# An mLSTM mixer's outputs with tokens on partitions, normed there and turned back

## The diff under test

It works in the mLSTM mixer alone. The two gate rows are split into fp32r high and low parts and broadcast over the partitions as 512-column fp32r products, with a mask added by a further product; ScalarE takes their exponentials straight from PSUM. In the scan the operands change places: tokens come out on partitions and the values with a column of ones (257 columns) are the moving operand, so one pair of products gives a chunk's outputs and denominators, and one gives the state's update. ScalarE copies each chunk's outputs, sums their squares, and scales them per token by a factor that holds denominator and norm; TensorE turns them back with 16 transposes a head, and VectorE multiplies them by the gate. The gain moves into the split of the mixed outputs. The fill tables are set anew.

```diff
-MLSTM_FILL = {"start": 7, "gate 0": 8, "gate 1": 8, "operands": 6, "scan": 8,
-              "state": 5, "den": 6, "sample": 6, "rows": 9, "output": 10, "outer": 5}
-MLSTM_LAST_FILL = {"start": 4, "gate 0": 4, "gate 1": 4, "operands": 4, "scan": 4,
-                   "state": 3, "den": 3, "sample": 3, "rows": 7, "outer": 2, "output": 8}
+MLSTM_FILL = {"start": 14, "operands": 12, "scan": 10, "state": 5, "sample": 8, "rows": 9, "sum": 8,
+              "outer": 8, "output": 12}
+MLSTM_LAST_FILL = {"start": 8, "operands": 8, "scan": 4, "state": 3, "sample": 4, "rows": 6, "sum": 4,
+                   "outer": 3, "output": 6}
...
+        row_parts_c = place("row_parts_c", [P, TOK], F32R, at=h_at + 7 * R)
+        rows_c = place("gate_rows_c", [P, TOK], at=region[0] + 10 * R)
+        v_tok = place("v_tok", [P, NC_, 2 * P + 1], at=extra)
+        o_tok = place("o_tok", [P, NC_, 2 * P + 1], at=region[0] + 12 * R)
...
+            def rows_of(parts, o, which, h, cols, last):
+                return nc.tensor.matmul(o, pick[0:100, which * HEADS + h:which * HEADS + h + 1].broadcast_to([100, P]),
+                                        parts[0:100, cols], start=True, stop=last)
+
+            def hide_later(b):
+                return nc.tensor.matmul(cut(MB[b][:], 4), ident_r[:], rep(hidden_r[:], 4), start=False, stop=True)
...
             def mixer_c(s, h):
-                over_partitions(sel(h, 100), rows_c[0:100, :], "dve")
-                claim(3, "dve")
-                mm(MB[3][:, NB:2 * NB], sel(64 + h, 100), rows_c[0:100, SEQ:TOK])
-                publish(mm(MB[3][:, 0:NB], sel(96 + h, 100), rows_c[0:100, SEQ:TOK]), 3)
+                for half in range(2):
+                    claim(half, "act")
+                    rows_of(row_parts_c, MB[half][:], 0, h, slice(half * 512, half * 512 + 512), False)
+                    publish(hide_later(half), half)
+                claim(3, "act")
+                mm(MB[3][:, 0:NB], sel(h, 100), rows_s[0:100, :], True, False)
+                mm(MB[3][:, 0:NB], sel(96 + h, 100), rows_s[0:100, :], False, True)
+                mm(MB[3][:, NB:2 * NB], sel(64 + h, 100), rows_s[0:100, :])
+                publish(mm(MB[3][:, 2 * NB:3 * NB], sel(32 + h, 100), rows_s[0:100, :]), 3)
+                for half, b in enumerate((2, 4)):
+                    claim(b, "act")
+                    publish(rows_of(row_parts_c, MB[b][:], 1, h, slice(half * 512, half * 512 + 512), True), b)
                 yield "start"
-                over_partitions(sel(32 + h, 100), rows_c[0:100, :], "act")
                 q, k = s[0], s[1]
-                yield "gate 0"
-                yield "gate 1"
                 yield "operands"
                 pe.wait_ge(*n.awaited(to_pe))
                 for half in range(2):
...
-                yield "output"
-                pe.wait_ge(*n.awaited(act_to_pe))
-                for tt in range(NT):
-                    claim(tt, "act")
-                    mm(MB[tt][:, 0:TT], ones, third(s[10], tt), True, False)
-                    publish(mm(MB[tt][:, 0:TT], ones, third(s[11], tt), False, True), tt)
+                yield "sum"
+                pe.wait_ge(*n.awaited(to_pe))
+                claim(2, "act")
+                publish(mm(MB[2][:, 0:NB], ones, small[:, 3 * NB:4 * NB]), 2)
                 for j in range(2):
                     yield "outer"
                     pe.wait_ge(*n.awaited(to_pe))
                     for half in range(2):
                         b = (3, 0)[half]
                         claim(b, "dve")
-                        publish(mm(MB[b][:], krow[0:NB, :], s[13][0:NB, half * 512:(half + 1) * 512]), b)
+                        publish(mm(MB[b][:], krow[0:NB, :], s[10][0:NB, half * 512:(half + 1) * 512]), b)
+                for half in range(2):
+                    yield "output"
+                    pe.wait_ge(*n.awaited(act_to_pe))
+                    for j in range(2):
+                        b = (1, 2, 4, 3)[2 * half + j]
+                        claim(b, "dve")
+                        for q in range(4):
+                            last = nc.tensor.transpose(MB[b][:, q * C:(q + 1) * C], o_tok[:, 4 * half + q, j * P:(j + 1) * P], ident)
+                        publish(last, b)
 
...
+            def low_of_mix(layer, X, c, tt):
+
+                hi, lo = (x[:, c, tt * TT:(tt + 1) * TT] for x in X)
+                m = MIX[:, c, tt * TT:(tt + 1) * TT]
+                if layer:
+                    stt(lo, m, vcol(V_ML + c % 2), hi.bitcast(F32), ALU.mult, ALU.subtract).then_inc(x_ready, 1)
+                else:
+                    tt_(lo, m, hi.bitcast(F32), ALU.subtract).then_inc(x_ready, 1)
+
...
             def mixer_c(s, h, start=None):
                 q, k = s[0], s[1]
-                for tt in range(NT):
-                    ps = take(tt)
-                    nc.vector.tensor_copy(third(s[12], tt), ps[:, 0:TT]).then_inc(*done(tt))
-                n.settle()
-                for c in range(NC_):
-                    last = ts_(chunk(s[11], c), chunk(s[12], c), gcol[:, c, h:h + 1], 0.0, ALU.add, ALU.min)
-                ps = take(3)
-
-                nc.vector.tensor_copy(small[:, 10 * NB:11 * NB], ps[:, NB:2 * NB])
-                tt_(small[:, 8 * NB:9 * NB], ps[:, 0:NB], s[12][:, SEQ:TOK], ALU.add).then_inc(*done(3))
-                tell(to_act)
                 if start:
                     start()
+                for j in range(4):
+                    nc.vector.tensor_copy(samp[:, j * NB:(j + 1) * NB], s[j][:, SEQ:TOK])
+                v.wait_ge(*n.awaited(to_dve))
                 yield "start"
-                v.wait_ge(*n.awaited(to_dve))
-                nc.vector.tensor_copy(samp[:, 0:NB], q[:, SEQ:TOK])
-                for j in range(3):
-                    nc.vector.tensor_copy(samp[:, (j + 1) * NB:(j + 2) * NB], s[j + 1][:, SEQ:TOK])
-                step(ts_(MIX[:, 2 * h, :], s[16][:], 1.0, None, ALU.add))
-                yield "gate 0"
-                v.wait_ge(*n.awaited(to_dve))
-                step(ts_(MIX[:, 2 * h + 1, :], s[17][:], 1.0, None, ALU.add))
-                yield "gate 1"
-                step(tt_(cut(s[11][:, 0:SEQ], NC_), cut(s[11][:, 0:SEQ], NC_), rep(causal, NC_), ALU.mult))
                 tt_(s[10][:], q[:], s[6][:], ALU.mult).then_inc(*n.made(to_pe))
                 yield "operands"
                 for half in range(2):
                     ps = take(half)
-                    tt_(cut(chunk(s[16], 4 * half, 4), 4), cut(ps[:], 4),
+                    tt_(cut(chunk(s[14], 4 * half, 4), 4), cut(ps[:], 4),
                         cut(chunk(s[11], 4 * half, 4), 4)[:, :, C - 1:C].broadcast_to([P, 4, C]), ALU.mult).then_inc(*done(half))
-                for half in range(2):
-                    ps = take(2 + half)
-                    nc.vector.tensor_copy(chunk(s[17], 4 * half, 4), ps[:]).then_inc(*done(2 + half))
-                for half in range(2):
-                    b = (4, 0)[half]
-                    ps = take(b)
-                    nc.vector.tensor_copy(chunk(s[13], 4 * half, 4), ps[:]).then_inc(*done(b))
+                for j, banks in enumerate(((2, 3), (4, 0))):
+                    for half, b in enumerate(banks):
+                        ps = take(b)
+                        nc.vector.tensor_copy(v_tok[:, 4 * half:4 * half + 4, j * P:(j + 1) * P], cut(ps[:], 4)).then_inc(*done(b))
                 n.settle()
                 for half in range(2):
                     ps = take(1 + half)
...
                         tell(to_pe)
                         yield "state"
 
-                ps = take(2)
-                rec = small[:, 11 * NB:12 * NB]
-                nc.vector.tensor_copy(rec, ps[:, 0:NC_]).then_inc(*done(2))
-                n.settle()
-                step(stt(rec, rec, -1.0, rec, ALU.mult, ALU.max))
-                step(tt_(rec, rec, gcol[:, :, HEADS + h], ALU.max))
-                nc.vector.reciprocal(rec, rec).then_inc(*n.made(to_pe))
-                yield "den"
-
-                v.wait_ge(*n.awaited(to_dve))
-                for half in range(2):
-                    ps = take(2 + half)
-                    for x in (12, 14):
-                        o = chunk(s[x], 4 * half, 4)
-                        last = tt_(o, o, ps[:], ALU.mult)
-                    last.then_inc(*done(2 + half))
-                n.settle()
-
                 qs, ks = samp[:, 0:NB], samp[:, NB:2 * NB]
                 sm = [small[:, j * NB:(j + 1) * NB] for j in range(12)]
                 n0 = vec[:, V_N0 + h * NB:V_N0 + (h + 1) * NB]
                 step(tt_(sm[1], n0, qs, ALU.mult))
                 tt_(sm[0], qs, ks, ALU.mult).then_inc(*n.made(to_pe))
+                v.wait_ge(*n.awaited(to_dve))
+                rec, den = sm[11], o_tok[:, :, 2 * P]
+                step(stt(rec, den, -1.0, den, ALU.mult, ALU.max))
+                step(tt_(rec, rec, gcol[:, :, HEADS + h], ALU.max))
+                step(nc.vector.reciprocal(rec, rec))
```

(153 more changed lines are left out.)

## What the kernel has to compute

```python
def step(carry, xs):
    cm, nv, m = carry
    q_c, k_c, v_c, b_c, dl_c, dm_c, qk_c, kl_c = xs
    inter = b_c + m[..., None]
    m_row = jnp.maximum(inter, dm_c)
    w_intra = jnp.exp(dl_c - m_row[..., None]) * qk_c
    w_inter = jnp.exp(inter - m_row)
    num = w_inter[..., None] * jnp.einsum('bhik,bhkv->bhiv', q_c, cm) + jnp.einsum('bhij,bhjv->bhiv', w_intra, v_c)
    den = w_inter * jnp.einsum('bhik,bhk->bhi', q_c, nv) + jnp.sum(w_intra, axis=-1)
    h = num / jnp.maximum(jnp.abs(den), jnp.exp(-m_row))[..., None]
    m_new = m_row[..., -1]
    f_state = jnp.exp(b_c[..., -1] + m - m_new)
    kw = k_c * jnp.exp(kl_c - m_new[..., None])[..., None]
    cm = cm * f_state[..., None, None] + jnp.einsum('bhjk,bhjv->bhkv', kw, v_c)
    nv = nv * f_state[..., None] + jnp.sum(kw, axis=-2)
    return (cm, nv, m_new), h
...
h = rmsnorm(h, mlstm_gain) * jax.nn.sigmoid(_heads(o_pre, C_HEADS))
return _merge(h).astype(xn.dtype) @ w_out, cm, nv, m
```

## Where the time went without the edit

| | |
|---|---|
| time, median of 3 | 2896.75 us (2896.36 to 2897.86) |
| profiled execution, its own time / its span | 2892.08 us / 2890.3 us |
| TensorE busy, share of the span | 2802.0 us, 97% |
| VectorE busy | 1595.6 us, 55% |
| ScalarE busy | 421.1 us, 15% |
| chain that ended last | PE 88%, DVE 8%, ACT 1%, issue 1%, DMA 1% |
| granted TensorE clock, mean | 0.986 |
| first and last state update of the mLSTM scans | 1702.8 us, 2056.0 us |

### Its profile

One profiled execution on the slowest core, in us unless ns is written; L12 is line 12 of the kernel. 1 busy time (PEld: TensorE's weight loads), 2 busy tenths in 40 slices (PEclk: granted clock), 3 DMA queues, 4 the chain that ended last, 5 costly groups with the idle time before them and its releaser, 6 DMA issues.

```text
span 2890.3 us, 42421 instructions
## 1 busy us (share of the span) xinstructions
PE 2802.0 (97%) x17818; PEld 2702.5 (94%) x17818; DVE 1595.6 (55%) x2938; ACT 421.1 (15%) x786; POOL 0.2 (0%) x4
## 2 busy tenths in 40 slices
PE   8999999999999999999999999999999999999998
PEld 8887888899899999999999999998899999999998
DVE  7655646555776345363466446446576355363563
ACT  4432514222330000000001011112130000000001
POOL 0000000000000000000000000000000000000000
PEclk9999999999999999999999999999999999999999
DMA  3010110111311111111112112022211111111121
GB/s 127 23 39 14 38 33 21 60 53 45 104 62 44 45 51 44 51 45 44 52 52 96 52 37 68 23 61 68 83 52 49 47 44 51 44 45 51 44 66 59
DMA packets 44990, 150.99 MB, mean 52 GB/s; under 512 B 6025, under 2 KB 11017, under 8 KB 43793
## 3 DMA queue, kind: packets, MB, share of 16 engines
q1 hardware_dynamic: 33984, 115.42, 12.6%
q10 hardware_dynamic: 10832, 32.99, 3.1%
HBM read 130.32 MB, written 18.08 MB: 51 GB/s over the span
## 4 chain that ended last, share of the span: by engine, by line
PE 88%; DVE 8%; ACT 1%; issue 1%; DMA 1%; DVEq 0%; ACTq 0%; SPq 0%
PE proj L339 70%; PE bank L410 11%; PE proj L683 3%; PE bank L397 1%; PE bank L407 1%; DVE w_lo L781 1%; DVE s L820 1%; DVE w_hi L779 1%; PE bank L362 0%; PE proj L362 0%; PE bank L650 0%; PE bank L428 0%; DVE s L1038 0%; DVE state L1084 0%; DVE s L969 0%
## 5 line engine op out<-in xcount | busy, mean ns | idle before, releaser
L339 PE MATMUL proj<-x_hi,w_hi 128*128 128x344 f32 x4572 | 1500.1, 328 | 24.3 <-DVE s L820 14.3
L339 PE MATMUL proj<-x_hi,w_lo 128*128 128x344 f32 x4572 | 1468.9, 321 | 0.0
L339 PE MATMUL proj<-x_lo,w_hi 128*128 128x344 f32 x4572 | 1468.8, 321 | 0.0
L339 PEld LDWEIGHTS proj<-x_hi,w_hi 128*128 128x128 f32 x4572 | 868.1, 190 | 44.8 <-issue 32.0
L339 PEld LDWEIGHTS proj<-x_lo,w_hi 128*128 128x128 f32 x4572 | 868.5, 190 | 2.5
L339 PEld LDWEIGHTS proj<-x_hi,w_lo 128*128 128x128 f32 x4572 | 867.5, 190 | 0.0
L1333 DVE TENSOR_TENSOR h<-h,proj 128x344 f32<-128x344 f32 x144 | 73.9, 513 | 372.2 <-PE proj L339 372.2
L781 DVE TENSOR_TENSOR w_lo<-w_raw,w_hi 128x1024 fp32r<-128x1024 f32 x195 | 239.0, 1226 | 6.8
L1318 DVE TENSOR_TENSOR mlp_t<-proj,rbc 128x344 f32<-128x344 f32 x192 | 99.0, 516 | 237.7 <-PE proj L339 224.0
L410 PE MATMUL bank<-s,s 128*128 128x128 f32 x1344 | 186.4, 280 | 7.2 <-ACT s L1530 2.9
L410 PEld LDWEIGHTS bank<-s,s 128*128 128x128 f32 x1344 | 164.2, 192 | 17.0 <-DVEq L766 7.0
(11 more groups left out here) (319 smaller groups left out, 2138.4 us busy)
## 6 DMA issues: line engine op xcount, KB each, us to landing
w_raw<-w_all SPq DMA_DIRECT2D x204, 512.0 KB, 3.4
h<-x SPq DMA_DIRECT2D x8, 516.0 KB, 9.1
h<-x ACTq DMA_DIRECT2D x8, 516.0 KB, 6.4
h_spill<-h ACTq DMA_DIRECT2D x8, 516.0 KB, 2.6
h<-h_spill ACTq DMA_DIRECT2D x8, 516.0 KB, 6.3
y<-h SPq DMA_DIRECT2D x24, 172.0 KB, 1.9
sample_C<-state_c ACTq DMA_DIRECT2D x4, 1024.0 KB, 4.8
s_state_c<-sample_C ACTq DMA_DIRECT2D x4, 1024.0 KB
```

The costliest lines, as they stand in the source:

```text
L339: last = nc.tensor.matmul(PJ[:, tt, 0:TT], w[slot][:, k, :], x[:, k, tt * TT:(tt + 1) * TT], start=(at == 0 and j == 0), stop=(at == len(o ...
```

## A guess before measuring

The prediction took TensorE, busy 97% of the span, to bound the kernel. Savings of 8.5 us a head, 34 us in four, against 6 us of new waits made 28 us less: 2868 us, between 2852 and 2884 us.

## On the chip

Change in run time: -1.2%.

The kernel after the change takes 2860.78 us (median of 4 runs, 2858.3 to 2862.63) against 2897.26 us before in the same comparison: ratio 0.9875, 95% interval 0.9861 to 0.9888, or 36.5 us less. The profiled execution's span fell by 33.8 us, from 2890.3 to 2856.5 us. The change is faster, inside the range that was given (2852 to 2884 us), by 7 us more than the likeliest case (2868 us).

What follows compares the result with a forecast made beforehand.

Steps and rivals of the forecast that it cites:

- the likeliest case: Whole kernel: 28 us less, giving a predicted time of 2868 us; 0.92 chance of being faster.
- TensorE bounds the stage: Mixer: TensorE, busy 97% of the span, gives saved time to the end nearly whole while fill covers waits.
- The scan was to save 0.56 us a chunk: Scan: 18 records in 1.92 us become six of 257 columns in 1.36 us, saving 4.5 us a head.
- The gate rows were to save 2.0 us a head: Gate rows: f32 products of 3.6 us a head become six 512-column fp32r products of 1.4 us, plus small pieces.
- The small pieces for the samples: Gate rows: a few more 8-column pieces, counted within the 2.0 us a head saved.
- The denominator's broadcast: Mixer's outputs: this broadcast goes, saving its 2.05 us a head.
- the turns were taken to cost as much as the norm's sums that went: Mixer's outputs: 32 transpose records, at 2.05 us per 16, cost about the 3.63 us of the norm's sums.
- The end of the last head was to wait 6 us more: Last head: little fill between outer products, output projection waits behind last transposes; 6 us of new waits.
- a sign of such waits: Last head before the change: the second outer product waited 0.97 us and then took 3.78 us.
- The strongest way to the other side: Scan: each chunk waits 1.2 us more, 32 chunks take back 38 us, about 2903 us; chance of slower 0.04.

## Review

### Why the prediction came out right, and where its terms were off

The main cause of the gain of 36.5 us is TensorE time: in a stage that TensorE bounds, the mLSTM mixer's own products became fewer and wider. The largest part is the one-column products of the scan. A chunk of the scan shortened from 4.36 to 3.66 us, 0.70 us, which is 22 us in 32 chunks of the 33.8 us by which the profiled span fell. With the tokens still on partitions but the denominator's column cut off again (256 and 1 columns) the chunk took 4.33 us and the kernel lost 24.1 us of its gain; cut into 128, 128 and 1 columns it took 4.36 us and lost 21.3 us. So it isn't the orientation and not the number of 128-column products, but six one-column records a chunk at 0.11 us each, 0.67 of the 0.70 us.

- TensorE bounds the stage, so its saved time comes off the end nearly whole: right. Busy time fell by 36.8 us and the span by 33.8 us.
- The scan was to save 0.56 us a chunk, 4.5 us a head. That fewer and wider records save it was right, the size too small: 0.70 us, 5.6 us a head. A chunk's length less 15 projection products at 0.157 us leaves 1.30 us for the six records, 0.22 us each where 0.23 us was reckoned, and 2.00 us for the products before, where 1.92 us was read.
- The gate rows were to save 2.0 us a head; they saved 1.6 us (two blocks that held TensorE 2.18 and 1.73 us became one of 2.28 us). The small pieces for the samples, reckoned at some 0.2 us, hold it 0.81 us (eight records, 1877.41 to 1878.22), 0.4 us more than the four records before. With the four broadcast products done in f32 again the kernel took 2868.22 us, 7.4 us more, so the number format is what counts there.
- The denominator's broadcast was priced at 2.05 us, its busy time; it held TensorE 1.79 us, since the last product's run-out overlaps what follows.
- This step failed: the turns were taken to cost as much as the norm's sums that went, 3.6 us, because an f32 product shows as two records and the turns were counted so too. A turn is one record. Sixteen held TensorE 1.74 us where the sums had held it 3.46 us, so 1.7 us a head was saved that the prediction had at nothing: 6.9 us in four heads, the largest of the terms that were off. The trace of before had the price: its keys and values are 24 turns a head, and they stand there as 24 records in 2.62 us, 0.11 us each.

```profile
1802.00 2.78 PE L407 MATMUL bank<-consts,s 128*128 128x128 f32 x24
1804.62 1.95 PE L410 MATMUL bank<-s,s 128*128 128x128 f32 x16
```

- The end of the last head was to wait 6 us more, at the outer products and behind the last turns. It did: from the start of its scan to the first drain of the second MLP TensorE idled 3.9 us before (134.09 us long, 130.16 busy) and 9.3 us after (130.43 long, 121.16 busy), 5.3 us more. Both outer products wait (1.48 and 1.45 us), and 4.62 us stand behind the last turns. What the prediction missed is that this is a matter of where the fill is put, the other products that go ahead of each step: with the fill tables of before carried over the 4.62 us vanished and the kernel took 2849.6 us, 11.2 us less than with the new ones. The 3.78 us of the second outer product before, which the prediction gave as a sign of such waits, is no wait: its stretch (2083.52 to 2087.23 us) has a granted clock of 0.50, the lower of the two levels (1.2 GHz), and the first outer product, at 1.00, held TensorE 1.91 us.
- Not foreseen: the last head waits less ahead of its scan. From the start of the third scan to that of the fourth TensorE idled 7.3 us in the kernel before (110.29 us long, 103.02 busy) and 4.0 us after (99.21 long, 95.23 busy). Before, VectorE copied the gate rows and added their columns (2005.87 to 2008.9 us) and only then made the low parts that the fill reads; now ScalarE takes the gate rows from PSUM, and the low parts come straight behind the weight split. The first wait for them fell from 4.48 to 0.93 us (0.92 us with the old tables too), here in the kernel before and after:

```profile
2009.98 0.62 PE L339 MATMUL proj<-x_hi,w_hi 128*128 128x344 f32 x1 [4.48 <-DVE x_lo L865]
```

```profile
1979.08 0.39 PE L347 MATMUL proj<-x_hi,w_hi 128*128 128x344 f32 x1 [0.93 <-DVE x_lo L871]
```

- The strongest way to the other side was that every chunk would wait 1.2 us for VectorE and ScalarE. No chunk waited: chunks start 3.64 to 3.68 us apart throughout the first three scans, and 2.69 to 2.72 us apart in the last, with nine projection products between in place of 15.

The terms close on the trace. In the second period, from the second scan to the third, they are 5.6 us for the scan, 1.6 us for the gate rows, 1.8 us for the denominator and 1.7 us for sums against turns, less 0.2 us for the samples' sum of squares and 0.4 us by which the block that turns keys and values held TensorE longer (4.77 us against 4.41; with the old fill tables it was 4.41 again): 10.1 us, where the period fell by 10.2 us. The first period fell by only 8.7 us, and the granted clock shows why: around the samples' products (1732 to 1746 us) its mean was 0.76, in the same stretch of the second period (1831 to 1845 us) 0.88, and the first period's busy time is 1.6 us longer (99.35 against 97.77 us). The third fell by 11.1 us, 3.3 us of it the waiting named above. Ahead of the first scan nothing was gained: from 1400 us to its start TensorE's busy time fell by 2.3 us and its idle time rose by 2.2 us, which is one new wait for a drain by VectorE, ahead of 1626.56 us. Why it came isn't shown; with the old tables it stands there too.

That the total came within 8 us of the likeliest case is in part luck. Terms of 1 to 7 us were off to both sides: what the scan and the turns save was put too low, what the gate rows and the denominator save too high, and the longer turning of keys and values was left out. The new fill tables cost 8 us of the span and 11 us of the median; with the old ones the change gains 47 us, and the time, 2849.6 us, lies below the range.

The rows of weight loads (PEld) show what a one-column record costs. In a chunk of the kernel before, 16 loads start from 1810.29 to 1812.07 us, 0.11 us apart, whether the product has 128 columns or one (`state,s` and `consts,s` are the one-column ones):

```profile
1810.29 0.30 PEld L410 LDWEIGHTS bank<-s,s 128*128 128x128 f32 x2
1810.51 0.30 PEld L410 LDWEIGHTS bank<-s,state 128*128 128x128 f32 x2
1810.73 0.30 PEld L410 LDWEIGHTS bank<-s,s 128*128 128x128 f32 x2
1810.96 0.30 PEld L410 LDWEIGHTS bank<-state,s 128*128 128x128 f32 x2
1811.18 0.30 PEld L410 LDWEIGHTS bank<-consts,s 128*128 128x128 f32 x2
1811.40 0.53 PEld L410 LDWEIGHTS bank<-s,s 128*128 128x128 f32 x4
1811.85 0.30 PEld L410 LDWEIGHTS bank<-consts,s 128*128 128x128 f32 x2
1812.07 0.19 PEld L339 LDWEIGHTS proj<-x_hi,w_hi 128*128 128x128 f32 x1
```

The Trainium skill, page "TensorE: Matmul & The Clock Gate", section "LDWEIGHTS (loading the stationary operand)", gives a weight load as P / 1.2 ns, where P is the number of weight columns. An estimate from that page for 128 columns is 107 ns, and the trace agrees: every product here loads its own weights, and a one-column record cost 0.11 us. No run has a one-column product that reuses loaded weights.

The Trainium skill, page "TensorEngine Tiling (Array Packing)", section "Instruction Overhead", says that a matmul with a free dimension of 1 has the same latency as one of 60. No run here shows that pair of widths; what the trace shows is 0.11 us for a record of one column, and 0.22 us for one of 257.

### What to carry to other kernels

A product with one moving column costs TensorE about half of one with 257 (0.11 against 0.22 us a record) where each loads its own weights, so a sum, a denominator or a norm that needs one column belongs as an extra column in a wide product that already holds those weights. Price a product by the distance from its start to the start of what follows, not by its busy time, and count its records for the operation at hand: an f32 turn is one, an f32 product two. When the time of steps shrinks, the waits at the end of the stage become visible, and fill put ahead of the last step can't cover the wait behind it: keep some fill for after the last hand-over, as the old tables did here.

### What the runs showed of the hardware

An f32 turn of 128x128 takes one record and 0.11 us (0.87 us for eight), half of a 128x128 f32 product, which took two records and 0.22 us in the denominator's broadcast (1.79 us for eight). The first projection product behind a block of f32 products often holds TensorE longer than the usual 0.157 us: 0.24 us behind the turns, 0.34 us behind a 257-column pair (1802.46 to 1802.80), 0.56 us behind the f32 gate rows, but 0.16 us behind the fp32r ones. A block's price is not over where the next block starts. One outer product held TensorE 1.91 us at a granted clock of 1.00 and its twin 3.71 us at 0.50, so a row that looks slow is checked against the granted clock before it is put down to a wait.
